# A hybrid attention and recurrence block: sums in the logits' banks, and rows spread on TensorE instead of transferred

## What was changed

The units y 0 to 3 go to banks 4, 5, 4 and 0 instead of 1, 0, 1 and 0, and the first two wait for masked logits. ScalarE splits the last slab directly after the one before it and empties the value banks before it loads the table for square roots. The residual sums are opened on TensorE with x times an identity scaled by alpha; the own rows are no longer transferred, and the norms' parameters arrive as one row of 2048 that TensorE spreads over the partitions with a column of ones, in place of eight products that did nothing else. The feed-forward's banks trade places, and GpSimd's two operations are left out.

```diff
+Y_BANK = (4, 5, 4, 0)
+FFN_BANK = (1, 0)
-X1T_BANK = (7, 4, 2, 3)
+X1T_BANK = (7, 4, 6, 0)
+SPREAD_BANK = (2, 3)
...
         @block.sync
-            sp.wait_ge(idx_done, PAIRS)
-            sp.dma_start(x1[:], x_own).then_inc(res_loaded, 16)
...
-            sp.dma_start(norms[:].rearrange("p n c -> p (n c)"), params).then_inc(par_loaded, 16)
+            sp.dma_start(norm_rows[0:1, :, :].rearrange("p n c -> p (n c)"), params).then_inc(par_loaded, 16)
...
         @block.tensor
-                if kind == "y":
-                    pe.wait_ge(unit_out, (OF_KIND["dv"][0], OF_KIND["dv"][3], j - 2, j - 2)[OF_KIND["y"].index(j)] + 1)
+                if kind == "y" and OF_KIND["y"].index(j) < 2:
+                    pe.wait_ge(masked, OF_KIND["y"].index(j) + 1)
+                elif kind == "y":
+                    pe.wait_ge(unit_out, (OF_KIND["y"][0], OF_KIND["dv"][3])[u] + 1)
...
             def open_sums(s):
+                rows = (xo, x1T)[s]
                 for part in range(2):
-                    one = ident_r[:]
-                    mm(ps[:, SUM_BANK[s][part], 0:256].rearrange("p (a b) -> p a b", b=P), one,
-                       one.unsqueeze(1).broadcast_to([P, 2, P]), start=True, stop=False).then_inc(sums_open, 1)
+                    for b in range(2):
+                        for half in range(2):
+                            mm(ps[OWN * half:OWN * (half + 1), SUM_BANK[s][part], b * P:(b + 1) * P],
+                               rows[:, 4 * half + 2 * part + b, :], alpha_ident[:], start=b == 0, stop=False)
+
+            def spread_rows():
+                pe.wait_ge(par_loaded, 16)
+                pe.wait_ge(ones_ready, 1)
+                for which in range(2):
+                    for half in range(2):
+                        last = mm(ps[OWN * half:OWN * (half + 1), SPREAD_BANK[which], :], ones[0:1, :],
+                                  norm_rows[0:1, 2 * which + half, :], start=True, stop=True)
+                last.then_inc(spread, 1)
...
-            keep_warm(8)
+            spread_rows()
...
         @block.scalar
-            def seed():
-                act.wait_ge(sums_open, 4)
-                act.wait_ge(x1_step, 2)
-                for part in range(2):
-                    last = cp(ps[:, SUM_BANK[1][part], 0:256], x1[:, 256 * part:256 * (part + 1)], ALPHA)
-                last.then_inc(seeded, 1)
...
             split_hi(5)
+            split_hi(6)
             act.wait_ge(mask_ready, 2)
             cp(gone[OWN:P, :], gone[0:OWN, :]).then_inc(mask_spread, 1)
             exps(0)
             exps(1)
             exps(2)
             exps(3)
+            for i in range(4):
+                out_of(dv[i])
             load_table(ACT.Sqrt)
-            for i in range(3):
-                out_of(dv[i])
-            split_hi(6)
-            out_of(dv[3])
             for i in range(4):
                 out_of(y[i])
...
         @block.vector
+            split_lo(6)
             for g in range(PAIRS):
                 dve.wait_ge(exp_done, g + 1)
...
-            split_lo(6)
-            dve.wait_ge(sums_open, 2)
-            dve.wait_ge(res_loaded, 16)
-            for part in range(2):
-                ins = V.tensor_scalar(ps[:, SUM_BANK[0][part], 0:256], x1[:, 256 * part:256 * (part + 1)], ALPHA, None, ALU.mult)
-            ins.then_inc(seeded, 1)
```

More of the change, by code:

```diff
@@ L193, in array_of, with build @@
     return name(n), sum(1 for m in range(n) if name(m) == name(n))
-def build(nc, first, x_own, absent, columns, params, slabs, out):
+def build(nc, first, absent, columns, params, slabs, out):
     with ExitStack() as ctx:
@@ L217, in build @@
         ident = keep("ident", [P, P])
-        ident_r = keep("ident_r", [P, P], F32R)
+        alpha_ident = keep("alpha_ident", [P, P])
         level_mask = keep("level_mask", [P, NL, CH // 2], I32)
@@ L302, in build @@
         iq_hi = at("iq_hi", [P, PAIRS, OWN], F32R, score_at)
+        out_n = at("out_n", [P, 512], F32, ik2_at)
         own_n = at("own_n", [P, 512], F32, bm_at + 2048)
-        x1 = at("x1", [P, 512], F32, ik2_at)
         o_n = at("o_n", [P, 2, P], F32, score_at)
@@ L308, in build @@
         x1T = at("x1T", [P, KT, OWN], F32, xo_at)
-        norms = at("norms", [P, 4, 512], F32, w_hi_at + 8192)
-        g1, b1, g2, b2 = (norms[:, i, :] for i in range(4))
+        norm_rows = at("norm_rows", [P, 4, 512], F32, w_hi_at + 8192)
+        g2 = at("g2", [P, 512], F32, w_hi_at + 8192)
+        ones = at("ones", [P, OWN], F32, hq_at + 2048)
         silu_n = at("silu_n", [P, 2, 512], F32, v_at)
@@ L321, in build @@
         first_hi, first_lo, x_hi_dve = sem("first_hi"), sem("first_lo"), sem("x_hi_dve")
-        small_loaded, gone_loaded, res_loaded, par_loaded = (
-            sem(s) for s in ("small_loaded", "gone_loaded", "res_loaded", "par_loaded"))
+        small_loaded, gone_loaded, par_loaded = (
+            sem(s) for s in ("small_loaded", "gone_loaded", "par_loaded"))
         hf_done, hf_out, iw_done = sem("hf_done"), sem("hf_out"), sem("iw_done")
         hi_done, lo_done, slab_used = sem("hi_done"), sem("lo_done"), sem("slab_used")
-        const_step, ident_ready, ident_r_ready, consts_ready = (
-            sem(s) for s in ("const_step", "ident_ready", "ident_r_ready", "consts_ready"))
+        const_step, ident_ready, alpha_ready, consts_ready = (
+            sem(s) for s in ("const_step", "ident_ready", "alpha_ready", "consts_ready"))
         xT_hi_done, xT_lo_done, xo_ready = (sem(s) for s in ("xT_hi_done", "xT_lo_done", "xo_ready"))
@@ L350, in build @@
         pT_done, pT_out, pv_done, aT_out = sem("pT_done"), sem("pT_out"), sem("pv_done"), sem("aT_out")
-        sums_open, seeded, sum_half, ln_step, ln_norm = (sem(s) for s in ("sums_open", "seeded", "sum_half", "ln_step", "ln_norm"))
+        sum_half, ln_step, ln_norm, spread, ones_ready, g2_ready = (
+            sem(s) for s in ("sum_half", "ln_step", "ln_norm", "spread", "ones_ready", "g2_ready"))
         stats_done, stats_spread = sem("stats_done"), sem("stats_spread")
-        x1T_ps, x1T_act, x1T_dve, x1_step = sem("x1T_ps"), sem("x1T_act"), sem("x1T_dve"), sem("x1_step")
+        x1T_ps, x1T_act, x1T_dve = sem("x1T_ps"), sem("x1T_act"), sem("x1T_dve")
         silu_done, h_done, h_ps, hT_out = (sem(s) for s in ("silu_done", "h_done", "h_ps", "hT_out"))
@@ L392, in unit_bank @@
             kind = UNITS[j][2]
-            return IK_BANK if kind == "ik" else DV_BANK[OF_KIND[kind].index(j)] if kind == "dv" else j % 2
+            at = OF_KIND[kind].index(j)
+            return IK_BANK if kind == "ik" else DV_BANK[at] if kind == "dv" else Y_BANK[at] if kind == "y" else j % 2
         def level_home(l):
@@ L426, in _ @@
             sp.dma_start(small_t[:], columns).then_inc(small_loaded, 16)
-            own_rows, parameters = ([n for n, f in enumerate(FREED[:NS]) if f[1] == e] for e in (DECAYED, VALUE0 + 1))
+            parameters = [n for n, f in enumerate(FREED[:NS]) if f[1] == VALUE0 + 1]
             for n in range(OWN_SLABS[KT // 2]):
@@ L431, in _ @@
                          ).then_inc(gone_loaded, 16)
-            for n in range(OWN_SLABS[KT // 2], own_rows[0]):
-                load(n)
-            sp.wait_ge(idx_done, PAIRS)
-            sp.dma_start(x1[:], x_own).then_inc(res_loaded, 16)
-            for n in range(own_rows[0], parameters[0]):
+            for n in range(OWN_SLABS[KT // 2], parameters[0]):
                 load(n)
             sp.wait_ge(unit_done, OF_KIND["y"][1] + 1)
-            sp.dma_start(norms[:].rearrange("p n c -> p (n c)"), params).then_inc(par_loaded, 16)
+            sp.dma_start(norm_rows[0:1, :, :].rearrange("p n c -> p (n c)"), params).then_inc(par_loaded, 16)
             for n in range(parameters[0], NS):
@@ L444, in _ @@
             sp.wait_ge(last_step, 3)
-            sp.dma_start(out[:, 0:256], x1[:, 0:256]).then_inc(stored, 16)
+            sp.dma_start(out[:, 0:256], out_n[:, 0:256]).then_inc(stored, 16)
             sp.wait_ge(stored, 32)
@@ L478, in unit @@
                             c = slice(i * 512 + (2 * u + part) * P, i * 512 + (2 * u + part + 1) * P)
-                            last = three(ps[:, j % 2, 256 * part:256 * part + 256], hi[:, c], lo[:, c],
+                            last = three(ps[:, unit_bank(j), 256 * part:256 * part + 256], hi[:, c], lo[:, c],
                                          AT_hi[:, i, :], AT_lo[:, i, :], i == 0, i == TILES - 1)
@@ L686, in open_sums @@
                 else:
-                    pe.wait_ge(ident_r_ready, 1)
+                    pe.wait_ge(alpha_ready, 1)
                     pe.wait_ge(masked, PAIRS)
                     pe.wait_ge(unit_out, OF_KIND["y"][2] + 1)
+                rows = (xo, x1T)[s]
                 for part in range(2):
-                    one = ident_r[:]
-                    mm(ps[:, SUM_BANK[s][part], 0:256].rearrange("p (a b) -> p a b", b=P), one,
```

(36 more changed lines are left out.)

## What the kernel has to compute

```python
proj = x @ w_in
a = sparse_attention(q, k, v, iq, ik, iw)   # an indexer's top 128 keys, ALiBi, softmax
r = hgrn2(hq, hf, hi) * norm_g * silu(hg)   # gated linear recurrence, RMS norm
x = layer_norm(ALPHA * x + concat(a, r) @ w_out, ln1_g, ln1_b)
x = layer_norm(ALPHA * x + (silu(x @ w_gate) * (x @ w_up)) @ w_down, ln2_g, ln2_b)
```

## The kernel as it stood

| what | us |
|---|---|
| median of 3 executions | 203.52 (203.35 to 204.09) |
| span of the profiled execution, slowest core | 202.2 |
| spans of the 8 cores | 198.8 to 202.2 |
| TensorE busy | 190.4 (94%) |
| VectorE busy | 94.7 (47%) |
| ScalarE busy | 70.3 (35%) |
| transfers | 61.98 MB, mean 306 GB/s |

### Its profile

The page is one execution under the profiler, slowest core; times in us unless marked ns, Lnnn a source line. Parts: engine busy times, 40 slices in busy tenths (PEclk is TensorE's granted clock), DMA queues, the critical chain, the costliest instruction groups (busy, mean ns, idle before and its releaser), DMA issues.

```text
span 202.2 us, 3120 instructions; the slowest of 8 cores (198.8 to 202.2 us)
## 1 busy us (share of the span) xinstructions
PE 190.4 (94%) x1270; PEld 128.0 (63%) x1270; DVE 94.7 (47%) x181; ACT 70.3 (35%) x117; POOL 45.6 (23%) x72
## 2 busy tenths in 40 slices
PE   6899999989999999999949999999999999999990
PEld 6688886358736888858839998663333333566650
DVE  3665901698979999999954012060101100100015
ACT  2227453665377651245294234041111110140000
POOL 7400599404304999200000000013000000000000
PEclk9999999999999999999996999999999999999999
DMA  6999999999999999999999999999999999999201
GB/s 141 259 319 312 344 332 367 269 355 344 342 345 340 345 337 356 313 299 328 332 316 326 331 340 329 339 342 342 344 352 347 358 339 345 321 301 355 102 0 52
DMA packets 9454, 61.98 MB, mean 306 GB/s; under 512 B 1184, under 2 KB 1440, under 8 KB 2272
## 3 DMA queue, kind: packets, MB, share of 16 engines
q1 hardware_dynamic: 9296, 61.66, 91.6%
q10 hardware_dynamic: 144, 0.13, 0.2%
HBM read 61.52 MB, written 0.26 MB: 305 GB/s over the span
## 4 chain that ended last, share of the span: by engine, by line
PE 66%; DVE 22%; ACT 4%; issue 3%; DMA 3%; DVEq 0%; ACTq 0%
PE ps L550 19%; PE ps L702 13%; PE ps L453 5%; DVE score L1165 5%; PE ps L454 5%; PE ps L455 5%; DVE top L1163 5%; DVE ring_lo L1033 4%; PE ps L530 4%; PE ps L531 4%; PE ps L524 3%; DMA first_raw<-in_first 3%; ACT w_hi L806 2%; PE ps L639 2%; DVE acc L1118 1%
## 5 line engine op out<-in xcount | busy, mean ns | idle before, releaser
L550 PE MATMUL ps<-ring,x1T 128*64 128x512 f32 (+1 forms) x120 | 23.8, 538 | 0.1
L1252 DVE TENSOR_TENSOR h_n<-ps,silu_n 64x512 f32<-64x512 f32 (+1 forms) x6 | 3.9, 650 | 37.2 <-ACT silu_n L1000 37.2
L550 PE MATMUL ps<-more,x1T 128*64 128x512 f32 x72 | 16.6, 596 | 0.0
L550 PEld LDWEIGHTS ps<-ring,x1T 128*64 128x64 f32 x120 | 8.3, 137 | 13.0 <-issue 11.4
L1033 DVE TENSOR_TENSOR ring_lo<-ring,w_hi 128x2048 fp32r<-128x2048 f32 x6 | 13.7, 2286 | 4.8 <-ACT w_hi L806 4.7
L1000 ACT ACTIVATE silu_n<-ps 64x512 f32<-64x512 f32 (+1 forms) x6 | 3.3, 553 | 34.8 <-PE ps L550 34.8
L550 PE MATMUL ps<-ring,xo 128*64 128x512 f32 x64 | 14.2, 595 | 0.0
L1222 DVE BATCH_NORM_STATS2 stats<-ps 128x6 f32<-128x256 f32 x4 | 1.7, 432 | 25.8 <-PE ps L702 25.8
L453 PE MATMUL ps<-xT_hi,w_hi 128*128 128x512 f32 x32 | 12.9, 402 | 0.9 <-DVE ring_lo L1033 0.9
L1355 POOL TENSOR_TENSOR x<-x1n,norms 128x512 f32<-128x512 f32 x1 | 1.3, 1273 | 53.9 <-DVE x1n L1237 53.9
L453 PE MATMUL ps<-w_hi,xT_hi 128*128 128x512 f32 x32 | 12.7, 396 | 0.0
(11 more groups left out here) (189 smaller groups left out, 372.5 us busy)
## 6 DMA issues: line engine op xcount, KB each, us to landing
ring<-in_w_in SPq DMA_DIRECT2D x14, 1024.0 KB, 29.4
ring<-in_w_ffn SPq DMA_DIRECT2D x13, 1024.0 KB, 18.8
more<-in_w_ffn SPq DMA_DIRECT2D x9, 1024.0 KB, 14.8
more<-in_w_down SPq DMA_DIRECT2D x6, 1024.0 KB, 29.6
ring<-in_w_down SPq DMA_DIRECT2D x5, 1024.0 KB, 23.1
ring<-in_w_out SPq DMA_DIRECT2D x4, 1024.0 KB, 23.9
first_raw<-in_first SPq DMA_DIRECT2D x4, 512.0 KB, 7.6
first_raw<-in_first SPq DMA_DIRECT2D x2, 1024.0 KB, 13.8
```

The lines of the kernel that those rows point to most:

```text
L550: last = mm(ps[OWN * half:OWN * (half + 1), o_bank, 0:cols], stationary, raw(n)[:, (2 * kk + half) * cols:(2 * kk + half + 1) * cols], sta ...
```

## Forecast, written ahead of the run

TensorE was taken to bound this stretch; 3.7 us for y 0's later start, 0.3 for slow products and 0.2 for openings gave about 4.2 us more, 207.7 us, between 206.3 and 209.8, slower with chance 0.90.

## On the chip

Slower: a run takes 3.3% more time than it did.

The changed kernel takes 210.65 us (median of 4 executions, 210.22 to 211.06) against 203.44 us for the kernel before, measured beside it (203.20 to 204.09): ratio 1.033, 95% interval 1.030 to 1.036. It is 7.2 us slower by the medians and 6.7 us by the ratio, where 4.2 us were forecast.

A forecast was written before the change was run, and what follows sets the result against it.

The forecast's parts named there:

- The products at half pace behind the wait: TensorE's products after the wait ahead of y 0: the longer wait costs perhaps 0.3 us more at the slower pace.
- The wait: TensorE ahead of y 0: ScalarE's early split delays the mask's copy, so y 0 starts near 108.4 us, 3.7 us later.
- The way to the other side: Half of w_hi free earlier, split fits 2.27 us idle before mask's copy: 199.6 us; faster by over 0.5% given 0.06.
- The openings: Opening the first residual sums on TensorE: eight products of 0.057 us, 0.46 instead of 0.23 us, counted as 0.2 us.
- The spread rows fit in the pause of the first norm: TensorE's products spreading the norms' parameters: they fit in the first norm's pause, with no cost in the sum.
- The transfers saved: Loads: the saved 1.25 MB buys nothing, since TensorE waits for no load in this stretch.

## Review

### Why the prediction had the direction and the cause right, and the size wrong

The main cause of the 7.2 us is the place of one split in ScalarE's program. The split of the last slab needs the half of `w_hi` that the last value products read, so ScalarE stands 10.4 us until they end; the copy of the mask, the biases and the masked logits all come behind it, and TensorE, which now opens y behind the masked logits, waits 6.26 us instead of 2.65. With the split alone put back behind the exponentials the kernel took 1.004 times the time before (1.000 to 1.008) instead of 1.033, which is 5.9 us of 203.44; with the split alone moved ahead in the kernel before it took 1.049 (1.043 to 1.055). With the split put back and identity products in place of the spreading products as well, which leaves out the second norm's scale and shift, it took 0.995 (0.991 to 0.999).

The size failed in two terms of the sum, 3.7 + 0.3 + 0.2 us, and in one that it put at nothing. The products at half pace behind the wait were to cost 0.3 us more and cost 1.2 us on the slowest core; the opening of the sums was to cost 0.2 us and cost 1.2 us; the spreading products were to cost nothing, and the feed-forward block behind them took up to 1.65 us longer.

- The wait. The prediction read from the program that the split would be held until about 102.2 us, and from the rows that y 0 would start 3.7 us later. Its length grew by 3.6 us. This step held.
- The way to the other side, a split that fits into ScalarE's idle time ahead of the mask's copy, did not come: the 10.38 us of idle time ahead of the split end with the value products. (Its time, 2.65 + 1.4 us off 203.52, comes to 199.5 us and not to the stated 199.6.)
- The products at half pace behind the wait. The prediction saw that products of the y units (the recurrence's scores times x) ran at half pace for 3.4 us behind the shorter wait, and allowed "perhaps 0.3 us more" for the longer one. On the slowest core the y units took 1.2 us more, at a granted clock of 0.51 for 6.3 us, before at 0.52 for 3.4 us. That is the lower of the two levels, 1.2 GHz. The row was read off one core: in the trace before, four of the eight cores kept a granted clock of 1.00 through their y units, though they too had waited 2.6 us, and after the change all eight fell. By core of one execution the y units took 13.0 to 14.5 us, before 12.1 to 13.2, in the mean 0.9 us more. The Trainium skill, "TensorE: Matmul & The Clock Gate", What's actually happening, names these two states of the clock, 1.2 and 2.4 GHz, and states that the number of products at the lower one differs between runs of one kernel. The trace agrees on the two levels, with 0.50 to 0.52 and 1.00, and shows such differences between the cores of one execution.
- The openings. The prediction took eight products of 0.057 us, 0.46 us, for the first sums and counted nothing for the second. But the row it divided, the recurrence's output products with 3.64 us for 64 instructions, holds 32 products, each of which shows as two instructions. Eight products are 16 instructions: 1.02 and 0.87 us against 0.23 and 0.43 before, 1.2 us instead of 0.2. This is read off the traces; no run took the openings back.
- "The spread rows fit in the pause of the first norm." In time they did: the pause from the start of the statistics to the feed-forward is 3.16 us, before 3.17. What failed is that the products which they replaced did more than pass the time. With the spreading products, one row deep and 64 columns wide, the first feed-forward block began at a granted clock of 0.50 on four of eight cores and took up to 8.74 us; with eight identity products in their place it took 7.09 us on all eight and the kernel fell to 1.025 (1.021 to 1.029). With the split put back, spreading products were followed by a slow block on five of eight cores, and identity products by one on a single core, where they had waited 2.0 us for the row of parameters. This term, up to 1.65 us on the cores that set the time, was not in the sum. Which property of the spreading products matters, their depth, their width or their number, was not tried, and why only some cores fall stays open.
- The transfers saved were worth nothing, as forecast: 1.3 MB less, and no wait of TensorE for a slab in the trace before or after. No run put them back.

On core 7, which the low clock left alone in the feed-forward, the span grew from 202.2 to 206.6 us, 4.4 us, near the 4.2 forecast. That is luck in part: the openings cost it 1.2 us as well, but its y units took 13.1 us, before 13.2, where 0.3 us more were forecast, and two shorter stretches gave back 0.3 us. So the misses are the openings and what the low clock does on the slowest of eight cores.

### What to carry to other kernels

An in-order engine that is given a task earlier takes on that task's wait for everything queued behind it: before moving an instruction ahead, look up what frees its buffers, and not only whether the engine has idle time there. Count products, not instruction records, when a duration is taken from a row, since a float32 product can show as two. Filler products between two busy stretches are part of the timing, and what replaces them has to be judged by the granted clock of what follows, on every core.

### What the runs showed of the hardware

An engine that is counted as busy does not by itself keep its clock: 1.93 us of products one row deep, in a pause of 3.16 us, were followed by a granted clock of 0.50 on four of eight cores, and 2.05 us of 128 by 128 products by 1.00 on all. Behind a further wait of 2.0 us the latter did not hold it either: with the split put back and identity products in the pause, on one core, they ran 2.79 us at a granted clock that fell (0.66 up to the feed-forward), and the first feed-forward block took 7.48 us instead of 7.09. The cores of one execution differ in this though they run the same program: behind the same wait of 2.6 us in the kernel before, the granted clock fell on four cores and stayed at 1.00 on the other four. And a load of 8 KB into a single partition, issued behind loads of 1 MB slabs, landed 12.0 us later with the split put back, where TensorE waited 1.1 us for it.
